# A hybrid RG-LRU and gated-DeltaNet layer on eight cores: LRU groups three slots ahead, four sample heads in a part of their own behind the slots, and four over three slots each

### Which function is being tuned?

```python
u = rms_norm(x, norm_pre)
z = einsum('btd,de->bte', u, w_in)          # lru_x, lru_gate, gdn q|k|v, gdn_gate, b, a, m_lru, m_gdn
# RG-LRU branch
xc = causal_depthwise_conv(lru_x) + b
r, ig = sigmoid(blockdiag(xc, wa) + ba), sigmoid(blockdiag(xc, wx) + bx)
log_a = 8 * r * log_sigmoid(a_logit);  a = exp(log_a);  mult = sqrt(1 - exp(2 * log_a))
h = scan(h = a * h + mult * ig * xc);  lru_out = h * silu(lru_gate)
# gated DeltaNet branch, 8 heads of 128x128 states, in chunks
q, k, v = silu(causal_depthwise_conv(qkv));  q, k = l2_normalize(q) * 128**-0.5, l2_normalize(k)
v_new = u_i - w_i @ S;   o_i = q_i @ S + a_i @ v_new;   S = S * exp(g_last) + k_i.T @ v_new
gdn_out = rms(o) * gdn_norm_w * silu(gdn_gate)
# merge
y = (sigmoid(m_lru) * (lru_out @ w_br_lru) + sigmoid(m_gdn) * (gdn_out @ w_br_gdn)) @ w_out
x_new = x + rms_norm(y, norm_post)
```

### What was edited?

- The LRU runs three slots ahead (LEAD = 3): slot t now starts LRU unit t + 3, and units 0, 1 and 2 are computed inside the normalisation, on banks that the normalisation gives up. The beta gate becomes a tanh of half the argument instead of a sigmoid, and the first LRU weights are loaded ahead of the DeltaNet weights. The slots are 40 instead of 45.
- Sample heads 0 to 3 start in every third slot (slots 18, 21, 24, 27 for the first product). The product with the old states and its copy are cut into four parts over two slots; what follows it is one slot later, and the additions go over two slots.
- Sample heads 4 to 7 leave the slots. Behind the slots every engine has a part of its own for them, with the product of the next head in the middle of the present one and with decay and addition in one operation of DVE in place of one of POOL and one of DVE. The old states of heads 4 to 7 are loaded from slot 33 on, those of 6 and 7 into the space of the DeltaNet weights.

The diff, cut to its core:

```diff
-NSLOT = 45
+NSLOT = 40
+LEAD = 3
 def sample_head(t):
-    i = t - 16 if t < 33 else t - 25
-    return i // 2 if i % 2 == 0 and 0 <= i < (8 if t < 33 else 16) else None
+    return (t - 16) // 3 if t % 3 == 1 and 16 <= t < 28 else None
+def lru(t):
+    return t + LEAD if t >= 0 else -1
@@ pe_program, in the loop over the slots
-            self.pe_s0(e, t - 2)
-            self.pe_kvS(e, t - 3, 0)
+            self.pe_s0(e, t - 2, 0)
+            self.pe_s0(e, t - 3, 2)
+            self.pe_kvS(e, t - 4, 0)
+            self.pe_kvS(e, t - 5, 3)
             self.pe_z0(e, t, 0)
-            self.pe_kvS(e, t - 3, 1)
...
-            self.pe_l0(e, t - 1, 1)
-            self.pe_kvS(e, t - 3, 2)
+            self.pe_l0(e, lru(t - 1), 1)
+            self.pe_s0(e, t - 2, 1)
+            self.pe_s0(e, t - 3, 3)
+            self.pe_kvS(e, t - 4, 1)
...
-            self.pe_uw(e, t - 2)
-            self.pe_kvS(e, t - 3, 3)
-            self.pe_l1(e, t, 0)
-            self.pe_ou(e, t - 2)
+            self.pe_uw(e, t - 3)
+            self.pe_kvS(e, t - 4, 2)
+            self.pe_l1(e, lru(t), 0)
+            self.pe_ou(e, t - 3)
...
+        self.pe_tail(e)
         self.pe_merge(e)
@@ pe_norm, in the loop over the tiles
+            for r in range(LEAD):
+                if i == 4 * r + 5:
+                    self.pe_l0(e, r, 0)
+                    self.pe_l1(e, r, 0)
+                if i == 4 * r + 6:
+                    self.pe_l0(e, r, 1)
+                    self.pe_l1(e, r, 1)
+                if i == 4 * r + 8:
+                    self.pe_pax(e, r)
@@ pe_s0
-        for s_ in range(16):
-            ins = e.matmul(self.bank(4)[:, s_ * 16:(s_ + 1) * 16], lhsT=self.s0[(4 * i + s_ // 4) % 8][:, s_ % 4, :],
+        for s_ in range(4 * p, 4 * p + 4):
+            ins = e.matmul(self.bank(4)[:, s_ * 16:(s_ + 1) * 16], lhsT=self.old(i, s_ // 4)[:, s_ % 4, :],
@@ pe_tail
+        products(4)
+        for i in range(4, 8):
...
+            e.wait_ge(self.wsq_ok.s, self.wsq_ok[i])
+            e.matmul(u[:, 0:128], lhsT=self.yTS[:, i - 4, :], rhs=self.v2S[:, i - 4, :], start=True, stop=False)
+            e.matmul(u[:, 0:128], lhsT=self.wsq[:, 0, :], rhs=self.idf[:], start=False, stop=True).then_inc(*self.uw_ok.up(i))
+            if i < 7:
+                products(i + 1)
+            e.wait_ge(self.vnS_ok.s, self.vnS_ok[i])
+            e.matmul(u[:, 128:256], lhsT=self.idf[:], rhs=self.wsq[:, 1, :], start=True, stop=False)
+            e.matmul(u[:, 128:256], lhsT=self.vnS[0][:], rhs=self.aqkS[:, i - 4, :], start=False, stop=True).then_inc(*self.ou_ok.up(i))
+            for v in range(4):
...
+                e.wait_ge(self.vnm_ok.s, self.vnm_ok[(i, v // 2)])
+                e.matmul(self.bank(4 + v), lhsT=self.kdS[:, i - 4, :],
@@ act_norm, in the loop over the tiles
+            for r in range(LEAD):
+                if i == 4 * r + 7:
+                    self.act_ltap(e, r)
+                if i == 4 * r + 8:
+                    self.act_lx16(e, r)
+                if i == 4 * r + 9:
+                    self.act_gates(e, r)
+                    self.act_la(e, r)
+                if i == 4 * r + 10:
+                    self.act_lm(e, r)
+                    self.act_lm2(e, r)
+        self.act_gates(e, 2)
         e.wait_ge(self.sc_dve.s, self.sc_dve["zba"])
-        e.activation(out=self.beta[:], in_=self.zba[:, :, 0:8], func=AF.Sigmoid).then_inc(*self.sc_act.up("beta"))
+        e.activation(out=self.beta[:], in_=self.zba[:, :, 0:8], func=AF.Tanh, scale=0.5).then_inc(*self.sc_act.up("beta"))
+        self.act_la(e, 2)
@@ dve_norm, in the loop over the tiles
+            for r in range(LEAD):
+                if i == 4 * r + 7:
+                    for k in range(3):
+                        self.dve_lconv(e, r, k)
+                if i == 4 * r + 11:
+                    self.dve_lsc(e, r)
@@ dve_tail
+            for v in range(4):
+                if v == 2 and i < 7:
+                    values(i + 1)
+                e.wait_ge(self.kvS_ok.s, self.kvS_ok[(i, v)])
+                x = self.old(i, v)
+                for s_ in range(4):
+                    ins = e.scalar_tensor_tensor(out=x[:, s_, :], in0=x[:, s_, :], scalar=self.eglS[:, 4 * v + s_, i:i + 1],
+                                                 in1=self.bank(4 + v)[:, s_ * 128:(s_ + 1) * 128], op0=ALU.mult, op1=ALU.add)
+                ins.then_inc(*self.snew_ok.up((i, v)))
+        self.dve_otS(e, 33)
@@ pool_tail
+        for i in range(4, 8):
+            e.wait_ge(self.vnS_ok.s, self.vnS_ok[i])
+            for v in range(2):
...
+                e.tensor_tensor(out=self.half(v), in0=self.vnS[0][:].unsqueeze(1).broadcast_to([128, 8, 128]),
+                                in1=self.selc[:, 8 * v:8 * v + 8].unsqueeze(2).broadcast_to([128, 8, 128]), op=ALU.mult).then_inc(
+                    *self.vnm_ok.up((i, v)))
+        self.pool_outS(e, 33)
@@ sp_program, in the loop over the slots
-            self.sp_lo(e, t - 2)
-            self.sp_goS(e, t - 10)
-            self.sp_snew(e, t - 4)
+            self.sp_lo(e, lru(t - 2))
+            self.sp_goS(e, t - 14)
+            self.sp_snew(e, t - 6)
             self.sp_s0(e, t - 1)
+        self.sp_tail(e)
         self.sp_merge(e)
```

More of the change, by code:

```diff
@@ L247, in tensors, with old, half @@
             self.so48, self.so3, self.so17 = ring(m, "so48_", 2, [48, 512]), ring(m, "so3_", 2, [3, 512]), sb(m, "so17", [17, D])
+    def old(self, i, v):
+        if i < 6:
+            return self.s0[(4 * i + v) % 8][:]
+        return self.gw[i % 2][v][:].rearrange("p k t -> p (k t)").bitcast(F32).rearrange(G3, t=128)
+    def half(self, v):
+        return self.gB[0][:].rearrange("p c t -> p (c t)").bitcast(BF16).rearrange("p (s t) -> p s t", t=128) if v else self.vnm[:]
     def kq(self, q):
@@ L377, in pe_program @@
             self.pe_b(e, t - 1, 1)
[L378 removed]
+            self.pe_ssS(e, t - 13)
             self.pe_WS(e, t - 2, 0)
@@ L432, in pe_setup @@
         e.wait_ge(self.k_pool.s, self.k_pool["selT"])
-        e.matmul(self.bank(0)[:, 0:128], lhsT=self.selT[:], rhs=self.selT[:], start=True, stop=True).then_inc(*self.k_pe.up("blk"))
+        e.matmul(self.bank(2)[:, 0:128], lhsT=self.selT[:], rhs=self.selT[:], start=True, stop=True).then_inc(*self.k_pe.up("blk"))
     def pe_old_states(self, e):
@@ L454, in pe_zba @@
         for k in range(KC):
-            ins = e.matmul(self.bank(0)[:, i * 16:(i + 1) * 16], lhsT=self.xn[:, k, i * 128:(i + 1) * 128], rhs=self.wba[:, k, :],
+            ins = e.matmul(self.bank(2)[:, i * 16:(i + 1) * 16], lhsT=self.xn[:, k, i * 128:(i + 1) * 128], rhs=self.wba[:, k, :],
                            start=(k == 0), stop=(k == KC - 1))
@@ L829, in pe_state, with pe_tail, products @@
         ins.then_inc(*self.so_pe.up(i))
+    def pe_tail(self, e):
+        def products(i):
+            b = i % 2
+            rel = (self.wsq_ok, i - 2) if i >= 6 else self.z_rel[b]
+            e.wait_ge(rel[0].s, rel[0][rel[1]])
+            e.wait_ge(self.d_s0[i % 2].s, self.d_s0[i % 2][(i, 3)])
+            for s_ in range(16):
+                ins = e.matmul(self.bank(b)[:, s_ * 16:(s_ + 1) * 16], lhsT=self.old(i, s_ // 4)[:, s_ % 4, :],
+                               rhs=self.wq32[:, i - 4, s_, :, :].rearrange("p a t -> p (a t)"), start=True, stop=True)
+            ins.then_inc(*self.s0z_ok.up(i))
+        e.wait_ge(self.wT_ok.s, self.wT_ok[33])
+        e.wait_ge(self.qt_ok.s, self.qt_ok[33])
+        e.wait_ge(self.v2_ok.s, self.v2_ok[33])
+        e.wait_ge(self.aqk_ok.s, self.aqk_ok[33])
+        e.wait_ge(self.kd_ok.s, self.kd_ok[33])
+        products(4)
+        for i in range(4, 8):
+            u = self.bank(2 + i % 2)
+            if i == 4:
+                e.wait_ge(self.m_rel[0].s, self.m_rel[0][self.m_rel[1]])
+            elif i == 5:
+                e.wait_ge(self.y_ok.s, self.y_ok[(33, self.last(33))])
+            else:
+                e.wait_ge(self.oS_ok.s, self.oS_ok[i - 2])
+            e.wait_ge(self.wsq_ok.s, self.wsq_ok[i])
[7 more added lines that the diff above has]
+            for v in range(4):
+                if i > 4:
+                    e.wait_ge(self.snew_ok.s, self.snew_ok[(i - 1, v)])
+                elif v < 2:
+                    rel = self.k1_rel if v else self.k0_rel
+                    e.wait_ge(rel[0].s, rel[0][rel[1]])
+                elif v == 2:
+                    e.wait_ge(self.s32_ok.s, self.s32_ok[(32, 3)])
+                else:
+                    e.wait_ge(self.osq_ok.s, self.osq_ok[32])
+                    e.wait_ge(self.ot_ok.s, self.ot_ok[32])
+                e.wait_ge(self.vnm_ok.s, self.vnm_ok[(i, v // 2)])
+                e.matmul(self.bank(4 + v), lhsT=self.kdS[:, i - 4, :],
+                         rhs=self.half(v // 2)[:, 4 * (v % 2):4 * (v % 2) + 4, :].rearrange("p s t -> p (s t)"), start=True, stop=True).then_inc(
+                    *self.kvS_ok.up((i, v)))
+        self.m_rel = (self.oS_ok, 6)
```

(102 more changed lines are left out.)

159 lines of the change are left out of this document (87 added, 72 removed).

### What did one profiled run look like?

The page is one execution under the profiler, slowest core; times in us unless marked ns, Lnnn a source line. Parts: engine busy times, 40 slices in busy tenths (PEclk is TensorE's granted clock), DMA queues, the critical chain, the costliest instruction groups (busy, mean ns, idle before and its releaser), DMA issues.

```text
span 1475.4 us, 28884 instructions; the slowest of 8 cores (1445.5 to 1475.4 us)
## 1 busy us (share of the span) xinstructions
PE 1097.4 (74%) x7379; PEld 619.2 (42%) x7379; DVE 863.6 (59%) x1778; ACT 861.8 (58%) x1630; POOL 784.6 (53%) x1015
## 2 busy tenths in 40 slices
PE   2658877888877678787778887665359995977954
PEld 2524444444444445545444444433225442433442
DVE  3648999999897596685899897322213321211212
ACT  4438988888888475575788887544201241432444
POOL 2027778787777585775778677455411131221212
PEclk9979999999999797897999998666569997998987
DMA  9413334344344244424355232412365423122122
GB/s 217 110 40 57 63 59 72 58 70 61 58 61 69 58 75 73 94 59 88 65 95 76 43 72 44 84 38 60 89 204 161 139 72 100 53 65 84 58 72 86
DMA packets 90286, 118.19 MB, mean 80 GB/s; under 512 B 10665, under 2 KB 63017, under 8 KB 88850
## 3 DMA queue, kind: packets, MB, share of 16 engines
q1 hardware_dynamic: 78098, 92.71, 24.8%
q0 software_dynamic: 12032, 23.63, 11.8%
HBM read 112.16 MB, written 38.27 MB: 102 GB/s over the span
## 4 chain that ended last, share of the span: by engine, by line
PE 41%; issue 14%; ACT 12%; DVE 12%; DMA 10%; POOL 8%; SPq 2%; DVEq 0%; POOLq 0%; ACTq 0%
PE ps L856 15%; PE ps L874 4%; PE ps L517 4%; DMA s_s<-sgS 4%; PE ps L524 4%; PE ps L753 4%; DMA s_gx<-go_scratch 3%; DVE s_cv L1420 3%; DMA s_xt<-xp 2%; DVE s_rw L1521 2%; ACT s_yT L1098 2%; PE ps L666 1%; PE ps L657 1%; ACT L1138 1%; PE ps L561 1%
## 5 line engine op out<-in xcount | busy, mean ns | idle before, releaser
L1420 DVE SCALAR_TENSOR_TENSOR s_cv<-ps,s_vecs,s_cv 128x509 f32<-128x509 f32 (+2 forms) x288 | 213.1, 740 | 20.6 <-ACT s_cv L974 17.5
L517 PE MATMUL ps<-s_xn,s_gw 128*128 128x512 bf16 x512 | 145.8, 411 | 37.7 <-DVE s_zc L1426 22.9
L1098 ACT CAST s_yT<-ps 128x512 bf16<-128x512 f32 x192 | 111.8, 582 | 90.0 <-PE ps L666 87.7
L1675 DVE SCALAR_TENSOR_TENSOR s_ms<-s_ms,ps 128x512 f32<-128x512 f32 (+1 forms) x80 | 47.8, 607 | 195.8 <-PE ps L856 188.6
L1521 DVE TENSOR_TENSOR s_rw<-ps,s_p2I 128x512 bf16<-128x512 f32 x196 | 134.1, 684 | 47.6 <-PE ps L657 46.7
L2028 POOL TENSOR_TENSOR s_mgd<-s_ms 128x512 bf16<-128x512 f32 (+1 forms) x40 | 44.0, 1102 | 200.6 <-DVE s_ms L1675 200.6
L524 PE MATMUL ps<-s_xn,s_gw 128*128 128x512 bf16 x512 | 143.7, 407 | 2.6 <-ACT s_wT L1114 2.4
L856 PE MATMUL ps<-s_xn,s_mw 128*128 128x512 bf16 (+1 forms) x640 | 127.1, 353 | 10.5 <-DMA s_mw<-mw_scratch 10.5
L1258 ACT ACTIVATE s_ms<-ps 128x512 f32<-128x512 f32 (+1 forms) x80 | 40.4, 533 | 159.1 <-PE ps L856 146.1
L856 PE MATMUL ps<-s_lx,s_mw 128*128 128x512 bf16 (+1 forms) x320 | 70.5, 367 | 53.5 <-DMA s_gx<-go_scratch 53.5
L657 PE MATMUL ps<-s_nA,s_yT 128*128 128x128 bf16 x768 | 76.8, 224 | 31.6 <-ACT s_yT L1098 28.6
(11 more groups left out here) (298 smaller groups left out, 2961.9 us busy)
## 6 DMA issues: line engine op xcount, KB each, us to landing
s_Gr<-row_scratch SPq DMA_DIRECT2D x34, 256.0 KB, 4.8
s_Er<-row_scratch SPq DMA_DIRECT2D x34, 256.0 KB, 6.8
s_xt<-xp SPq DMA_DIRECT2D x16, 512.0 KB, 8.9
s_gw<-winr POOLq DMA_DIRECT2D x32, 256.0 KB, 6.6
s_s<-sgS SPq DMA_DIRECT2D x32, 256.0 KB, 5.7
o_sgs<-s_s SPq DMA_DIRECT2D x32, 256.0 KB, 4.1
s_mw<-mw_scratch SPq DMA_DIRECT2D x8, 1024.0 KB, 5.9
s_xr<-xp SPq DMA_DIRECT2D x16, 512.0 KB, 4.5
```

The source lines that it names most:

```text
L517: e.matmul(self.bank(b), lhsT=self.gw[h % 2][j][:, k, :], rhs=self.xn[:, k, s * 512:s * 512 + 512], start=(k == 0), stop=False)
L1098: e.copy(out=self.pick(self.yT, self.yTS, q)[:], in_=self.bank(3).rearrange(G3, t=128)).then_inc(*self.y_ok.up((q, k)))
L1420: ins = e.scalar_tensor_tensor(out=out[:, sh:512], in0=z[:, 0:512 - sh], scalar=w, in1=out[:, sh:512], op0=ALU.mult, op1=ALU.add)
```

### What were the times without the change?

| | |
|---|---|
| median of 3 runs | 1472.37 us (1472.26 to 1476.87) |
| the profiled execution | 1476.94 us, span of its slowest core 1475.4 us |
| spans of the eight cores | 1445.5 to 1475.4 us |
| busy over the span | PE 74%, DVE 59%, ACT 58%, POOL 53% |
| chain that ended last | PE 41%, issue 14%, ACT 12%, DVE 12%, DMA 10%, POOL 8%, SP queue 2% |

### Did it help?

Change in run time: -2.9%.

| | before | after |
|---|---|---|
| median of 4 runs each | 1474.62 us | 1432.77 us |
| ratio of the undisturbed runs | | 0.9707, 95% interval 0.9667 to 0.9747 |
| profiled execution, slowest core's span | 1475.4 us | 1429.9 us |
| spans of the eight cores | 1445.5 to 1475.4 us | 1412.8 to 1429.9 us |

One of the four runs after took 1498.91 us with four cores at a lower clock; it is left out of the ratio. The kernel became 2.9% faster.

The account below looks back on a forecast made before the run. The prediction held that in the last stretch no engine but the chain, one head after another, bounds the kernel. Its terms summed as 1472 - 30 - 20 + 14 = 1436 us, range 1408 to 1464 us.

Parts of the forecast that it names:

- The last stretch: From 942 us to the merge's first matmul at 1094: 152 us become 122, 30 us less.
- Heads 0 to 3: Slots with the first four sample heads: 18 us a head, 72 in all, of which 20 us go.
- I take 5 us off each head: Heads 0 to 3: product in four parts where TensorE would wait, states' load wait of 6 us a head stays; 20 us less.
- The normalisation: Three LRU units add 22 us on ScalarE and 15 on VectorE, part beneath the loads of x; 14 us more.
- the overlap: In the normalisation: part of the three units' 22 us of ScalarE work lies beneath the loads of x, leaving 14 us more.
- The remaining slots: All other slots keep the same load, so their time stays unchanged.
- The way to the other side: Normalisation 35 us more, heads 0 to 3 give nothing, last part gains only 25: 1482 us; chance of slower 0.08.

### Why was the prediction right, and where it was not?

Predicted were 1436 us and measured 1433. The direction and the main mechanism were right, but three of the four terms were off, in both directions, and it was luck that the total came out so close: the errors cancelled. The main cause of the outcome: behind the last sample unit the kernel used to run LRU slots and four sample heads through each other, each head a chain of load, product and additions; with the LRU ahead and the heads on their own, this stretch fell from 167 to 112 us, and that pays for 22 us more in the normalisation. Neither half does it alone: the lead alone gave 0.999 of the kernel before, the separate part alone 0.985 (0.978 to 0.992); the two together 0.977 (0.968 to 0.986), and with the first four heads spread 0.971. The intervals of the middle two overlap; the lengths of that stretch tell them apart, 151 us with the separate part alone, 141 with the lead alone, 113 with both. With the lead there, moving the heads behind the slots in plain order gave 14 us of it (141 to 127), and the next head's product in the middle of the present one another 15 (127 to 112).

- **The last stretch, predicted 30 us less; 55 us less to the merge's first matmul, and 4 more behind it.** That no engine bounded it and that the chain did was right. The term was mis-sized in each of its pieces. The end of the stretch was misread by 9 us: the merge's first matmul stood at 1085.3 us, and 1094 was the first one that the chain shows, behind the wait for the merge's inputs. In the slowest cores' traces the work between unit 33 (933.1 us) and the first separate product (991.0 us) took 58 us; the prediction counted from 942 us, 26 behind unit 33 (915.6 us in the kernel before), and its four LRU slots of 12 us make 74 with them. The four heads took 39 us up to the last masked values (991.0 to 1030.2) instead of 44: they came every 9.7 us instead of 11, because the next head's product of 6.6 us covers copy, values and both masked products; with that product moved to the end a head took 13.7 us and the stretch 127 us. And behind the last masked values it took 17.6 us, not 30: the second sample unit's output was estimated at 8 us on top of 22, but the wait for the merge's inputs, 13.9 us in the chain before, is no longer in it; there the weights' load of 6.0 us stands.
- **Heads 0 to 3, predicted 20 us less: 5 us less between units 16 and 33, and 9 us as the difference to the changed kernel with these heads put back.** The step that failed is "I take 5 us off each head": the spread and the cutting gave 7 to 9 us for the four heads together, not 20, and the lead seems to take 4 of them back. Cutting the product in four doesn't help the part that stands first, since that is where PE waits for the load, and that wait stayed: 16.5 us for these four heads before and 18.5 us after, means of the cores. Why the rest of the cutting gave no more is open. The prediction had seen the wait and left it where it was (at 6 us a head, the average over all eight heads; for these four it was 4), but not that it was the larger thing. With the loads issued one slot earlier, and nothing else, this stretch lost 23.6 us and the kernel took 0.952 of the kernel before. The first load had been issued at 508.9 us, behind a row load that waits for one of POOL's last operations in the slot (it ended at 507.5 us), and PE's product started at 521.0; a slot earlier it is issued at 490.8, and the product started at 519.1 with no wait for the load. The Trainium skill, "DMA: Bandwidth & Descriptors", section "Rules for kernel authors", gives as the rule to issue a transfer early and to wait for it late; the two traces agree, with 24 us between them in this stretch.
- **The normalisation, predicted 14 us more: 22 us more.** The work was priced rightly, 22 us of ScalarE for three LRU units: it had 20 us more (58.0 against 37.8 us up to unit 0). The step that failed is the overlap, work less what lies beneath the loads of x, with nothing for the waits that an LRU unit brings along. Up to the square of the eighth tile the two traces are within 1.5 us; from there the loop over the tiles takes 48.4 us instead of 25.9, with 16.8 us more work on ScalarE and 5.8 us more idle time. About 4 us of the work do lie beneath the loads, for ScalarE's waits for them fell from 5.2 to 0.9 us, and its other idle time fell by 4; but 13.8 us of waits for the LRU's operations on VectorE, TensorE and POOL came in. In the chain before, the loads of x ended at 46 us; in the chain after, ScalarE, VectorE, PE and POOL take turns from 33 us on. Each LRU unit brings two table loads of 1.28 us to ScalarE; four of them, 5.1 us, lie in this loop, where there was none before. From the last operation ahead of such a load to the first behind it, it took 1.3 us (45.19 to 46.50 us). The Trainium skill, "ScalarE: Activation LUTs", section "What ACT_TABLE_LOAD costs", gives 1283 ns for the load, which the trace has, and 1380 ns of drain on top, 2.66 us in all, which this trace doesn't show; the measured 1.3 us decides. The stretch behind, with the gates' rows, took 35.7 us in both kernels: there an LRU unit was free.
- **The remaining slots, predicted unchanged:** 363.0 and 363.8 us from unit 0 to 16. Right.

The sum of the four: 59 + 5 - 22 - 1 = 41 us on the means of the cores; the prediction had 30 + 20 - 14 = 36. The last stretch gave 29 us more than predicted, heads 0 to 3 gave 15 less and the normalisation cost 8 more. The way to the other side that the prediction named (35 us more in the normalisation, nothing from heads 0 to 3, 25 us from the last part) came partly true in its first two steps; the last stretch, with 59 us, outweighed them.

Not settled is why the lead takes 26 us off the last stretch with the heads in the slots and 38 us with the heads behind them; the trace of the lead alone shows the heads' loads and products in the chain where the LRU had been, but how the remaining 12 us divide between them wasn't tried. In the separate part only the place of the product was taken back by itself; the old states loaded ahead and the decay and addition in one operation were not. What the lower clock in the normalisation (0.70 for 1.00) costs isn't separated either. Nor was it tried to put the LRU's first units all into the stretch with the gates' rows.

### What carries over to other kernels?

Two kinds of work that each leave engines idle need not fill each other's gaps where both are chains in one fixed order: here pulling them apart, the LRU to the front and half of the heads behind one another, took the mean of the cores from 1462 to 1430 us, and either move alone to 1459 and 1447. When several long chains of the same kind follow one another, put the next one's longest operation into the middle of the present one; it was worth 4 us of 13.7 from head to head, and 15 us in all. And before an operation is cut into parts, look at what stands in front of its first part: one line that issued four loads a slot earlier gave 24 us, more than the cutting.

### What did the runs show of the hardware?

Through the four separate heads PE was busy 36.1 of 38 us, yet the granted clock was 0.50 all the time, that is the 1.2 GHz level, and a head's product took 6.64 us for its 32 instructions. Around the first load of old states the changed kernel shows this (windows; start and end, length, busy time of PE, PEld, DVE, ACT, POOL with counts, then granted clock, DMA share and GB/s):

```profile
500.00:510.60 10.60, 7.82 (x67) 4.41 (x66) 8.48 (x20) 7.08 (x16) 9.21 (x12) 1.00 0.22 27
510.60:521.00 10.40, 2.64 (x20) 1.20 (x19) 6.02 (x13) 3.67 (x10) 3.46 (x11) 0.79 0.77 173
521.00:532.00 11.00, 8.36 (x44) 5.08 (x45) 3.61 (x8) 5.98 (x11) 4.19 (x6) 0.66 0.02 3
```

The clock was 1.00 while PE was busy 7.8 of 10.6 us, fell in the wait for the load, and the quarter of the product behind it took 1.86 us for 8 instructions, at a granted clock of 0.50 (517 to 525 us), the 1.2 GHz level. With the load issued a slot earlier the same quarter took 1.04 us, at 1.00 over the same microseconds, the 2.4 GHz level. So the wait also slowed the work that followed it. Why the clock stays low under the heads' small float32 matmuls, with PE hardly ever idle, no run here isolates.
